# First attention, query tiles 2 and 3: one output for two units of neighbouring pairs

### What is the reference?

```python
    s = jnp.einsum('bgrqd,bgqkd->bgrqk', q_c, kg).astype(jnp.float32) * scale
    p = masked_softmax(s, tmask[:, :, None])
    return jnp.einsum('bgrqk,bgqkd->bgrqd', p.astype(vg.dtype), vg)
...
    o_win = banded_attention(q, kw, vw, WIN_LEN)
...
    o = gates[..., 0, None] * o_cmp + gates[..., 1, None] * o_slc + gates[..., 2, None] * o_win
    return from_q_groups(o) @ w_o
```

### Which lines change?

In tiles 2 and 3 the units are put in the order (c, m), (c+1, m), and two of them share one output: the exponentials of both go to one of two `PT_` buffers, the output matmuls take both pairs as their columns (256 in place of 128), and the weights, their copy and the product are made once. The number of weight transposes stays. Units of tiles 0 and 1 and of the second attention have an output each, as before. The counts of the semaphores `w_ready`, `w_copied`, `o_mm` and `o_done` go by outputs, and a second buffer of `PT_` lies elsewhere in the arena. The diff, cut to its core:

```diff
-NSA_UNITS = [(c, 1 if i >= 2 else 2, m, i) for i in range(NT) for c in range(0, 8, 1 if i >= 2 else 2) for m in range(2)]
+NSA_UNITS = [(c + r, 1 if i >= 2 else 2, m, i) for i in range(NT) for c in range(0, 8, 2) for m in range(2)
+             for r in range(2 if i >= 2 else 1)]
...
+def outputs_of(units):
+    return [(c, 2, m, i) for c, pairs, m, i in units if c % 2 == 0]
+NSA_OUTS, SWA_OUTS = outputs_of(NSA_UNITS), outputs_of(SWA_UNITS)
+OUT_OF = [n for n, i in enumerate(o[3] for o in NSA_OUTS) for _ in range(2 if i >= 2 else 1)]
+OUT_OF += [len(NSA_OUTS) + n for n in range(len(SWA_OUTS))]
+def last_unit(o):
+    return max(v for v in range(len(OUT_OF)) if OUT_OF[v] == o)
+def ends_output(v):
+    return last_unit(OUT_OF[v]) == v
...
-        PT_ = carve(o1 + 10240, 2, 2, S)
+        PT_ = [carve(o1 + 10240, 2, 2, S), carve(o1 + 5632, 2, 2, S)]
...
     (ScalarE)
                     if v >= 2:
                         act.wait_ge(pt_mm, 2 * (v - 1))
+                    if v >= 4:
+                        act.wait_ge(w_ready, OUT_OF[v - 4] + 1)
...
-                    if v >= 2:
-                        act.wait_ge(o_mm, v - 1)
-                    nc.scalar.copy(PT_[:, v % 2, 1, 0:n], psum(7, n)).then_inc(pt_a, 1)
+                    o = OUT_OF[v]
+                    if o >= 2:
+                        act.wait_ge(o_mm, o - 1)
+                    nc.scalar.copy(PT_[o % 2][:, c % 2, 1, 0:n], psum(7, n)).then_inc(pt_a, 1)
...
-                    if v > v0:
-                        copy_weight(v - 1)
+                    if v > v0 and ends_output(v - 1):
+                        copy_weight(OUT_OF[v - 1])
...
     (VectorE)
                     if v + 1 < last:
                         evac(v + 1)
-                        weight(v + 1)
-                    if v > v0:
-                        output(v - 1)
-                output(last - 1)
+                        if ends_output(v + 1):
+                            weight(OUT_OF[v + 1])
+                    if v > v0 and ends_output(v - 1):
+                        output(OUT_OF[v - 1])
+                output(OUT_OF[last - 1])
...
     (TensorE)
-                    pe.wait_ge(w_ready, v + 1)
-                    for r in range(pairs):
-                        nc.tensor.transpose(PS[:, v % 2, P * (2 + r):P * (3 + r)], WN[:, v % 2, r], ident[:])
+                    pe.wait_ge(w_ready, o + 1)
+                    for r in range(2):
+                        nc.tensor.transpose(PS[:, o % 2, P * (2 + r):P * (3 + r)], WN[:, o % 2, r], ident[:])
...
-                            pt = PT_[:, v % 2, hh, 0:P * pairs * len(js)].rearrange("p (r j q) -> p j r q", r=pairs, q=P)
-                            ins = mm(PS[DH * hh:DH * hh + DH, v % 2, 0:P * pairs].rearrange("p (r q) -> p r q", q=P), V[:, j, g],
-                                     pt[:, n], start=(n == 0), stop=(n == len(js) - 1))
+                            pt = PT_[o % 2][:, 0, hh, 0:P * 2 * len(js)].rearrange("p (r j q) -> p j r q", r=2, q=P)[:, n] \
+                                if pairs == 2 else PT_[o % 2][:, :, hh, P * n:P * (n + 1)]
+                            ins = mm(PS[DH * hh:DH * hh + DH, o % 2, 0:2 * P].rearrange("p (r q) -> p r q", q=P), V[:, j, g],
+                                     pt, start=(n == 0), stop=(n == len(js) - 1))
...
-                    output(v)
+                    if ends_output(v):
+                        output(OUT_OF[v])
```

More of the change, by code:

```diff
@@ L425, in _ @@
                 if w == W0["nsa_o"] + 2:
-                    attention_out("nsa_o", NSA_UNITS, 0, False)
+                    attention_out("nsa_o", NSA_OUTS, 0, False)
                 if w == W0["swa_o"] + 2:
-                    attention_out("swa_o", SWA_UNITS, len(NSA_UNITS), True)
+                    attention_out("swa_o", SWA_OUTS, len(NSA_OUTS), True)
                 for stage in GATED:
@@ L745, in evac, with copy_weight @@
                     act.wait_ge(pt_mm, 2 * v + 2)
-                    if v >= 2:
-                        act.wait_ge(o_mm, v - 1)
-                    nc.scalar.copy(PT_[:, v % 2, 1, 0:n], psum(7, n)).then_inc(pt_a, 1)
[L750 to L755, removed]
+                    o = OUT_OF[v]
+                    if o >= 2:
+                        act.wait_ge(o_mm, o - 1)
+                    nc.scalar.copy(PT_[o % 2][:, c % 2, 1, 0:n], psum(7, n)).then_inc(pt_a, 1)
+                def copy_weight(o):
+                    act.wait_ge(o_mm, o + 1)
+                    if o >= 2:
+                        act.wait_ge(o_done, o - 1)
+                    nc.scalar.copy(WB[:, o % 2], PS[:, o % 2, 2 * P:4 * P].rearrange("p (r q) -> p r q", q=P)
                                    ).then_inc(w_copied, 1)
@@ L768, in attention @@
                     evac(v)
-                    if v > v0:
-                        copy_weight(v - 1)
+                    if v > v0 and ends_output(v - 1):
+                        copy_weight(OUT_OF[v - 1])
                     if last_query and v == v0 + 1:
                         last_query(1)
-                copy_weight(last - 1)
+                copy_weight(OUT_OF[last - 1])
             def residual_squares(stage, q):
@@ L1378, in evac, with weight @@
                     dve.wait_ge(pt_mm, 2 * v + 1)
[L1379 to L1383, removed]
+                    o = OUT_OF[v]
+                    if o >= 2:
+                        dve.wait_ge(o_mm, o - 1)
+                    nc.vector.tensor_copy(PT_[o % 2][:, c % 2, 0, 0:n], psum(6, n)).then_inc(pt_d, 1)
+                def weight(o):
+                    v = last_unit(o)
                     c, pairs, m, i = units[v - v0]
+                    c -= c % 2
                     dve.wait_ge(p_exp, 2 * v + 2)
[L1386 to L1390, removed]
+                    total, inv = sums[:, v % 4], tot
+                    if pairs == 1:
+                        total = sums[:, v % 4 - 1:v % 4 + 1, :, 0].rearrange("p r h -> p h r")
+                    out = WN[:, o % 2].rearrange("p r (h d) -> p h r d", d=DH)
+                    spread = lambda x: x.unsqueeze(3).broadcast_to([P, 2, 2, DH])
+                    if o >= 2:
+                        dve.wait_ge(o_mm, o - 1)
                     if swa:
-                        step.mark(nc.vector.tensor_tensor(inv, total, esk[:, v % 4, :, 0:pairs], ALU.add))
+                        step.mark(nc.vector.tensor_tensor(inv, total, esk[:, v % 4], ALU.add))
                         step.wait()
@@ L1398, in weight @@
                         g = GT[:, i].rearrange("p (g r x) -> p g r x", g=NG, x=3)
-                        g = g[:, 2 * (c // 4):2 * (c // 4) + 2, c % 4:c % 4 + pairs, 1 + m]
+                        g = g[:, 2 * (c // 4):2 * (c // 4) + 2, c % 4:c % 4 + 2, 1 + m]
                         step.mark(nc.vector.reciprocal(inv, total))
@@ L1402, in weight, with output @@
                         nc.vector.tensor_tensor(out, spread(inv), spread(g), ALU.mult).then_inc(w_ready, 1)
[L1403 to L1408, removed]
+                    dve.wait_ge(w_ready, o + 1)
+                def output(o):
+                    m = (SWA_OUTS if swa else NSA_OUTS)[o - OUT_OF[v0]][2]
+                    dve.wait_ge(o_mm, o + 1)
+                    u = (o - OUT_OF[v0]) // (1 if swa else 2)
                     if u >= 2:
                         dve.wait_ge(merged, chunks[u - 2])
-                    dve.wait_ge(w_copied, v + 1)
-                    nc.vector.tensor_tensor(TO[u % 2][m][:, 0:pairs], PS[:, v % 2, 0:P * pairs].rearrange("p (r q) -> p r q", q=P),
-                                            WB[:, v % 2, 0:pairs], ALU.mult).then_inc(o_done, 1)
+                    dve.wait_ge(w_copied, o + 1)
+                    nc.vector.tensor_tensor(TO[u % 2][m], PS[:, o % 2, 0:2 * P].rearrange("p (r q) -> p r q", q=P),
+                                            WB[:, o % 2], ALU.mult).then_inc(o_done, 1)
                 chunks, done = [], NT * KT if swa else 0
-                for c, pairs, m, i in units:
+                for c, pairs, m, i in SWA_OUTS if swa else NSA_OUTS:
                     if m == (0 if swa else 1):
@@ L1427, in attention @@
                 evac(v0)
-                weight(v0)
+                weight(OUT_OF[v0])
                 if queries:
@@ L1996, in turn, with output @@
                         ins.then_inc(pt_mm, 1)
-                def output(v):
+                def output(o):
+                    v = last_unit(o)
                     c, pairs, m, i = units[v - v0]
@@ L2001, in output @@
                     pe.wait_ge(pt_a, v + 1)
-                    if v >= 2:
-                        pe.wait_ge(o_done, v - 1)
-                    pe.wait_ge(w_ready, v + 1)
-                    for r in range(pairs):
-                        nc.tensor.transpose(PS[:, v % 2, P * (2 + r):P * (3 + r)], WN[:, v % 2, r], ident[:])
+                    if o >= 2:
+                        pe.wait_ge(o_done, o - 1)
+                    pe.wait_ge(w_ready, o + 1)
```

(6 more changed lines are left out.)

### What did one profiled run look like?

The page is one execution under the profiler, slowest core; times in us unless marked ns, Lnnn a source line. Parts: engine busy times, 40 slices in busy tenths (PEclk is TensorE's granted clock), DMA queues, the critical chain, the costliest instruction groups (busy, mean ns, idle before and its releaser), DMA issues.

```text
span 1630.5 us, 20903 instructions
## 1 busy us (share of the span) xinstructions
PE 1601.1 (98%) x7986; PEld 1267.7 (78%) x7986; DVE 988.7 (61%) x1412; ACT 626.1 (38%) x1224; POOL 641.1 (39%) x417
## 2 busy tenths in 40 slices
PE   8999999999999999999999999999899999999998
PEld 6888667677888666688888888878568888888886
DVE  7987255567835787736555664457854665556444
ACT  4232334544633776533222223244654222223233
POOL 3444302054422342344444444444344444444442
PEclk9999999999999999999999999999999999999998
DMA  7322201042221000023232223222002222323231
GB/s 259 104 91 96 85 14 52 14 185 93 94 76 65 14 2 2 2 91 103 92 103 91 103 91 116 91 91 104 27 11 85 101 102 92 102 92 103 92 103 52
DMA packets 37811, 133.80 MB, mean 82 GB/s; under 512 B 4752, under 2 KB 5200, under 8 KB 37200
## 3 DMA queue, kind: packets, MB, share of 16 engines
q1 hardware_dynamic: 35840, 125.71, 22.5%
q10 hardware_dynamic: 1872, 6.75, 1.1%
HBM read 130.35 MB, written 2.10 MB: 81 GB/s over the span
## 4 chain that ended last, share of the span: by engine, by line
PE 93%; DVE 3%; ACT 1%; issue 1%; DMA 0%; POOL 0%; ACTq 0%; SPq 0%; DVEq 0%
PE ps L1615 19%; PE ps L1617 19%; PE ps L1616 19%; PE ps L2061 5%; PE ps L2062 5%; PE ps L2063 5%; PE ps L1979 3%; PE ps L2013 3%; PE ps L1994 3%; PE ps L1818 2%; PE ps L1730 2%; PE ps L1700 1%; PE ps L1984 1%; PE ps L1752 1%; PE ps L1602 1%
## 5 line engine op out<-in xcount | busy, mean ns | idle before, releaser
L439 POOL TENSOR_TENSOR sb_w_lo<-sb_raw,sb_w_hi 128x1024 fp32r<-128x1024 f32 x226 | 554.9, 2456 | 814.6 <-ACT sb_w_hi L467 784.4
L1615 PE MATMUL ps<-sb_x_hi,sb_w_hi 128*128 128x512 f32 x1352 | 530.2, 392 | 2.7 <-DVE sb_arena L1412 1.8
L1617 PE MATMUL ps<-sb_x_hi,sb_w_lo 128*128 128x512 f32 x1352 | 526.3, 389 | 0.0
L1616 PE MATMUL ps<-sb_x_lo,sb_w_hi 128*128 128x512 f32 x1352 | 526.0, 389 | 0.0
L467 ACT CAST sb_w_hi<-sb_raw 128x1024 fp32r<-128x1024 f32 x226 | 237.7, 1052 | 648.3 <-PE ps L1617 474.6
L1615 PEld LDWEIGHTS ps<-sb_x_hi,sb_w_hi 128*128 128x128 f32 x1352 | 253.8, 188 | 59.0 <-issue 3.5
L1616 PEld LDWEIGHTS ps<-sb_x_lo,sb_w_hi 128*128 128x128 f32 x1352 | 253.8, 188 | 53.3 <-issue 1.2
L1617 PEld LDWEIGHTS ps<-sb_x_hi,sb_w_lo 128*128 128x128 f32 x1352 | 253.7, 188 | 52.9
L1452 DVE TENSOR_TENSOR sb_x_lo<-sb_arena,sb_x_hi 128x512 fp32r<-128x512 f32 x44 | 98.4, 2243 | 104.4 <-ACT sb_x_hi L797 104.4
L2063 PE MATMUL ps<-sb_x_hi,sb_w_lo 128*128 128x512 f32 x336 | 130.7, 389 | 0.0
L2061 PE MATMUL ps<-sb_x_hi,sb_w_hi 128*128 128x512 f32 x336 | 130.7, 389 | 0.0
(11 more groups left out here) (305 smaller groups left out, 1869.5 us busy)
## 6 DMA issues: line engine op xcount, KB each, us to landing
sb_raw<-in_w SPq DMA_DIRECT2D x227, 512.0 KB, 3.2
sb_arena<-in_cmp_w1k ACTq DMA_DIRECT2D x1, 2048.0 KB, 11.0
sb_arena<-in_cmp_w1v ACTq DMA_DIRECT2D x1, 2048.0 KB, 16.0
out<-sb_resid SPq DMA_DIRECT2D x8, 256.0 KB, 2.3
sb_resid<-in_x SPq DMA_DIRECT2D x4, 256.0 KB, 7.0
sb_resid<-in_x ACTq DMA_DIRECT2D x4, 256.0 KB, 7.3
sb_arena<-in_pool_w SPq DMA_DIRECT2D x1, 1024.0 KB, 12.3
sb_arena<-in_invc SPq DMA_DIRECT2D x1, 1024.0 KB, 14.3
```

The costliest lines, as they stand in the source:

```text
L439: nc.gpsimd.tensor_tensor(WL[:, w % SPL], raw[:, w % RAW], WH[:, w % SPL].bitcast(F32), ALU.subtract).then_inc(tile_split, 1)
L1615: mm(out, WH[:, s, k], XH[:, k], start=(k == 0), stop=False)
L1616: mm(out, WH[:, s, k], XL[:, k], start=False, stop=False)
L1617: ins = mm(out, WL[:, s, k], XH[:, k], start=False, stop=(k == KT - 1))
```

### How fast was the old version?

| | before |
|---|---|
| time, median of 3 runs | 1630.89 us (1630.7 to 1631.31) |
| profiled execution: own time, span | 1632.27 us, 1630.5 us |
| TensorE matmul, weight load, share of the span | 98%, 78% |
| VectorE, ScalarE, GpSimd | 61%, 38%, 39% |
| granted TensorE clock, mean | 0.995 |

### Did it help?

New time over old: 1.0045, so close to no change.

The kernel became slower: 1638.66 us (1637.98 to 1639.93, 6 runs) against 1630.8 us (1630.51 to 1632.62, 6 runs) measured beside it; ratio 1.0045, 95% interval 1.0035 to 1.0055, which is 5.7 to 9.0 us. The profiled execution has a span of 1636.2 us, against 1630.5 us before.

The account below looks back on a forecast made before the run. TensorE was taken to bound the kernel; 2.7 us saved, against 1 us of stalls and 0.3 us at the last output, was stated as a net gain of about 1.5 to 2.5 us: 1628.8 us, range 1626.8 to 1631.0.

Parts of the forecast that it names:

- TensorE bounds the stretch: Attention tiles: TensorE is busy 98% of the span, so halved VectorE and ScalarE work lies beside the path.
- A merged output costs its columns and one wait: Tile 3 output: about 1.87 us against 2.04 us, saving 0.17 us a pair, 2.7 us over 16 pairs.
- 0.1 us of stall in 8 pairs: Tile 2, turning after a phase without output: exponentials end too late, some 0.1 us in 8 pairs, 1 us.
- The last output is longer with nothing beside it: End of the merged outputs: the last one is longer and uncovered, costing perhaps 0.3 us.
- The other side: All 16 pairs: shortened phase starves TensorE by 0.5 us, minus 2.7 us gained, 1636 us; slower by over 0.2%: 0.06.

### Why was the prediction wrong?

The main cause: the output matmuls of one unit were what covered the copies out of the turning banks. With two units' outputs merged, TensorE goes once in every pair from scores to turning to scores to turning with nothing between, and comes to the single turning bank of each head before VectorE and ScalarE have copied it out. By the weight loads it then stands 0.61 us a pair in tile 2 (0.13 for the first head, 0.48 for the second) and 0.53 us in tile 3 (0.10 and 0.43). Fifteen such stalls are about 8.5 us. That this is the cause two runs show from two sides. With the output matmuls alone put back unit by unit the kernel took 1631.87 us, ratio 1.0002 to the kernel before, where the change took 1638.66 us, ratio 1.0045. With the matmuls left merged, but a second bank for turning the second head and VectorE's product made early so that no other bank held TensorE instead, it took 1633.55 us, ratio 1.0011. Neither half of that repair did it alone: 1637.29 us with the second bank, 1639.49 us with the early product.

Point by point, each step of the prediction first:

- TensorE bounds the stretch, so only its own time counts, and copies and products lie beside the path. The first half was right: 40.00 of 40 us busy before. The conclusion drawn from it was the step that failed. That TensorE has no hole does not put the other engines off the path: their copies must be over before TensorE comes back to the bank, and they were only because one output, 1.02 us in tile 3, stood between. In tile 2 ScalarE's copy ended at 593.75 before the change, 0.18 us ahead of the next turning; in the kernel after it ended at 594.53, 0.65 us behind the start of the turning at 593.88.
- A merged output costs its columns and one wait, 1.87 us in place of 2.04 us, so 0.17 us is saved for each pair. Right in size: 649.35 to 651.22 is 1.87 us in tile 3, and the output in tile 2 takes 1.44 us. The place is in part luck. The saving is one of the waits that the weight load makes when TensorE goes from one kind of matmul to another; the wait between output and scores that the prediction saw go came back between turning and scores, with the same 0.17 us (592.80 in the kernel after), and a wait that it did not count went, the one between weight transposes and output (32 times and 5.3 us in the attention stretch before, 17 times and 2.9 us after). The Trainium skill, "TensorEngine Tiling (Array Packing)", section Tiling Modes, says that changing the tiling mode drains TensorE; the trace agrees, with 0.17 us of weight-load idle between weights of 128 by 64 and 64 by 128. With 16 pairs one wait less is the 2.7 us of the prediction.
- Against it stands 0.1 us of stall in 8 pairs, from the exponentials of tile 2. This term was mis-sized: 0.53 to 0.61 us in 15 pairs. The prediction held only the exponentials' end, 2.97 us after the scores, against the turning. The turning waits for two things, its own exponentials and the emptying of its bank, and the second was not looked at. ScalarE does the exponentials of the next unit first and the copy after them, so the copy ended at 594.53 where the exponentials ended at 594.07. With the second bank the turning ran through without a hole.
- The last output is longer with nothing beside it, 0.3 us. The right place, too small: TensorE idles 0.98 us ahead of the last weight transposes, waiting for VectorE's copy and weights; in the kernel before, another output stood there. The prediction's terms make 2.7 - 1.0 - 0.3 = 1.4 us, a little under the net gain of 1.5 to 2.5 us that it states.
- The other side: the short phase starves TensorE by 0.5 us in all pairs, 1636 us. This is what came, close to 0.5 us in 15 pairs; the prediction gave a slowdown of over 0.2% a chance of 0.06 and did not say what would starve TensorE. The sum from rows, 8.5 us of stalls + 1.0 us at the end - 2.7 us saved = 6.8 us, lies in the measured 5.7 to 9.0 us and near the 6.4 us by which the attention stretch is longer in the trace after (100.10 us against 93.73 us).

The first repair, a second turning bank alone, was expected to give 6.3 us and took 1637.29 us, 1.4 us less than the kernel after, which the overlapping intervals of the two ratios (1.0025 to 1.005 and 1.0035 to 1.0055) leave unclear. It had to take the bank from the outputs, and so the wait reappeared behind the turning as a wait for VectorE's product out of the one output bank, 0.45 us in tile 2 (600.49) and 0.26 us in tile 3 (654.99). Only with both waits gone did the time fall. The Trainium skill, "Perfetto Trace Analysis", section Optimizing Tensor Performance, advises that matmul groups rotate through different PSUM banks so that the copies out of one overlap the next group's matmuls; these runs agree, and add that with all eight banks in use a bank won in one place is lost in another.

What is left with both, 1.0011 or about 1.8 us, was not taken apart by a run. In the trace the attention stretch is 1.1 us longer than before (94.84 us against 93.73 us); a pair of tile 2 takes 5.33 us against 5.28 us before, one of tile 3 6.51 against 6.58 us, and TensorE waits 1.2 us ahead of the last weight transposes. That points to the end of the stretch, without showing it.

### What carries over to other kernels?

Before merging the steps of a pipelined loop, list for each buffer with a single copy (here a PSUM bank) what empties it, what stands ahead of that in its engine's queue, and which work of the bounding engine covers it now; work that looks like cost may be that cover. Here, merging the work of an engine that isn't the bottleneck brought nothing (with the output matmuls back unit by unit and the weights, copy and product still merged, VectorE fell by 2.4 of 40 us and the time stayed), and merging matmuls brought only one switch between kinds of matmul, for their columns stayed. After a wait is taken away, look in the trace where it went: here the next shared bank held TensorE for 0.45 us right behind the place that had been freed.

### What did the runs show of the hardware?

Going from turning (128 by 128) to scores (weights of 64 by 128) cost 0.17 us of weight-load idle in the kernel after (592.80), the same as from an output (128 by 64) to scores in the kernel before (646.36) and from weight transposes to an output (600.84 in the kernel with the second turning bank and the product made early). At the full granted clock of these stretches, a pair of the merged loop has three such waits in place of four.
